# Two of eight cross attention key tiles are projected between the sums, the spread and the first products of the mixer's norm

**Profiler page.** The page is one execution under the profiler, slowest core; times in us unless marked ns, Lnnn a source line. Parts: engine busy times, 40 slices in busy tenths (PEclk is TensorE's granted clock), DMA queues, the critical chain, the costliest instruction groups (busy, mean ns, idle before and its releaser), DMA issues.

```text
span 1644.9 us, 30942 instructions
## 1 busy us (share of the span) xinstructions
PE 1550.9 (94%) x11438; PEld 1371.9 (83%) x11438; DVE 1131.5 (69%) x1901; ACT 797.8 (49%) x1437; POOL 122.5 (7%) x139
## 2 busy tenths in 40 slices
PE   5899998889899999999899999999999889999998
PEld 3688887788688888877786699999898669999997
DVE  5986865554698898888735468885665765577654
ACT  2545553242554545422455557774445455566532
POOL 2000052421000000001000010001000001000000
PEclk8999998899899999999899999999899999999999
DMA  9345510001244544565342045556444214255552
GB/s 365 108 178 178 183 53 1 3 2 65 90 167 165 179 164 162 174 233 205 143 142 65 1 138 188 186 191 211 149 166 141 90 65 131 89 191 190 181 190 90
DMA packets 62956, 230.78 MB, mean 140 GB/s; under 512 B 6800, under 2 KB 8080, under 8 KB 62352
## 3 DMA queue, kind: packets, MB, share of 16 engines
q1 hardware_dynamic: 61408, 223.37, 39.7%
q0 software_dynamic: 1168, 5.80, 1.0%
q10 hardware_dynamic: 288, 0.33, 0.1%
HBM read 228.43 MB, written 1.05 MB: 140 GB/s over the span
## 4 chain that ended last, share of the span: by engine, by line
PE 71%; DVE 7%; ACT 3%; issue 2%; DMA 0%; POOL 0%; DVEq 0%; ACTq 0%; POOLq 0%
PE proj L653 20%; PE proj L655 19%; PE proj L654 19%; DVE w_low L2152 1%; ACT w_high L1639 1%; PE bank L705 1%; PE proj L1134 1%; PE proj L1136 1%; PE bank L912 1%; PE proj L1135 1%; PE bank L1149 1%; PE bank L713 1%; DVE scores L2664 0%; DVE pair_small L2665 0%; PE bank L1230 0%
## 5 line engine op out<-in xcount | busy, mean ns | idle before, releaser
L653 PE MATMUL proj<-h_high,w_high 128*128 128x256 f32 (+1 forms) x1776 | 582.0, 328 | 19.8 <-DVE h_low L2185 13.6
L655 PE MATMUL proj<-h_high,w_low 128*128 128x256 f32 (+1 forms) x1776 | 572.5, 322 | 0.0
L654 PE MATMUL proj<-h_low,w_high 128*128 128x256 f32 (+1 forms) x1776 | 571.1, 322 | 0.0
L2152 DVE TENSOR_TENSOR w_low<-w_raw,w_high 128x1024 fp32r<-128x1024 f32 x322 | 393.3, 1224 | 152.7 <-ACT w_high L1639 151.2
L1639 ACT ACTIVATE w_high<-w_raw 128x1024 fp32r<-128x1024 f32 x322 | 337.8, 1053 | 230.2 <-PE proj L655 226.9
L653 PEld LDWEIGHTS proj<-h_high,w_high 128*128 128x128 f32 x1776 | 337.5, 190 | 56.8 <-issue 18.9
L655 PEld LDWEIGHTS proj<-h_high,w_low 128*128 128x128 f32 x1776 | 338.0, 190 | 25.5
L654 PEld LDWEIGHTS proj<-h_low,w_high 128*128 128x128 f32 x1776 | 337.5, 190 | 26.1
L653 PE MATMUL proj<-act_high,w_high 128*128 128x256 f32 (+1 forms) x608 | 190.2, 313 | 0.2
L655 PE MATMUL proj<-act_high,w_low 128*128 128x256 f32 (+1 forms) x608 | 189.8, 312 | 0.0
L654 PE MATMUL proj<-act_low,w_high 128*128 128x256 f32 (+1 forms) x608 | 189.6, 312 | 0.0
(11 more groups left out here) (411 smaller groups left out, 1900.6 us busy)
## 6 DMA issues: line engine op xcount, KB each, us to landing
w_raw<-w_stream SPq DMA_DIRECT2D x322, 512.0 KB, 3.3
a_ring<-a_stream SPq DMA_DIRECT2D x80, 512.0 KB, 4.1
a_first<-a_head SPq DMA_DIRECT2D x4, 1024.0 KB, 17.9
a_first<-a_stream SPq DMA_DIRECT2D x4, 1024.0 KB, 18.6
x<-x_in SPq DMA_DIRECT2D x1, 2048.0 KB, 10.2
late_tab<-late_tables POOLq DMA_DIRECT2D x1, 1408.0 KB, 6.4
cond_rows<-cond_rows SPq DMA_DIRECT2D x1, 1024.0 KB, 5.5
cond_rows<-cond_rows POOLq DMA_DIRECT2D x1, 1024.0 KB, 5.0
```

Source lines behind the costliest of these rows:

```text
L653: mm(out_, wh, xh, start=first, stop=False)
L654: mm(out_, wh, xl, start=False, stop=False)
L655: return mm(out_, wl, xh, start=False, stop=last)
L2152: v.tensor_tensor(wl(n), RAW[:, n % 4, :], wh(n), ALU.subtract).then_inc(w_low, 1)
```

**Timings so far.**

- median of three runs: 1650.01 us
- profiled execution, its own time: 1646.69 us
- its span: 1644.9 us
- granted TensorE clock, mean over the span: 0.972
- TensorE matmul busy: 1550.9 us (94%)
- VectorE busy: 1131.5 us (69%)
- ScalarE busy: 797.8 us (49%)
- chain that ended last: TensorE 71%, VectorE 7%, ScalarE 3%
- one `split` of a block (w_high, ScalarE): 1053 ns mean, x322
- one `low` of a block (w_low, VectorE): 1224 ns mean, x322

**Reference program.**

```python
def first_block(...):
    ...
        lat = lat + g2 * conv_ffn(modulate(rms_norm(lat, norm2_g[i]), sh2, sc2),
                                  ffn_w_up[i], ffn_conv_w[i], ffn_w_down[i])
    ...
    return rms_norm(lat, final_g)

def second_block(x, mem, ...):
        h = rmsnorm(x, norm_mix_g[l])
        proj = h @ w_in[l]                                  # 1024 -> 3048 columns
        p_qn, p_qr, p_ckv, p_kr, p_qi, p_ki, p_wi, p_qkv = jnp.split(proj, split_at, axis=-1)
        ...
        o_a = dsa_sparse_attention(q_nope, q_rope, c_kv, k_rope, q_idx, k_idx, p_wi, w_uk[l], w_uv[l])
        ...
        o_b = dilated_attention(q_b, k_b, v_b).transpose(0, 2, 1, 3)
        ...
        x = x + heads @ w_out[l]
        hc = rmsnorm(x, norm_cross_g[l])
        m = rmsnorm(mem, norm_mem_g[l])
        qc = (hc @ w_q_cross[l]).reshape(B, S, CROSS_HEADS, CROSS_HEAD_DIM)
        kvc = (m @ w_kv_cross[l]).reshape(B, M, 2, CROSS_HEADS, CROSS_HEAD_DIM)
        ...
```

**Change tried.** The first two key tiles get a stage of their own, `xk0`, which stands ahead of `in2` in the order of the blocks. TensorE projects the first of them after the sums of squares and before the spread, the second after the spread and before the first tiles of `in2`. ScalarE copies the first out ahead of the norm's high parts. It copies the second out behind all eight high parts and two splits of weight blocks. The steps 0 and 1 of `SIDE` no longer have a tile; their index logits and latent queries stay. The amount of computation is the same.

```diff
-          ("ukv_v", 2, 8), ("out1", 8, 8), ("up1", 44, 44), ("dn1", 24, 8), ("in2", 22, 22), ("in2_v", 4, 2), ("xk", 8, 8),
+          ("ukv_v", 2, 8), ("out1", 8, 8), ("up1", 44, 44), ("dn1", 24, 8), ("xk0", 2, 2), ("in2", 22, 22),
+          ("in2_v", 4, 2), ("xk", 6, 6),
...
 # TensorE
             norm_sum("mix", 1, 0)
             norm_sum("final1", 0, 2)
+            pe.wait_ge(n_lo, NORM_S0["mem"] + KC)
+            tile(B0["xk0"], T0["xk0"], CTX, SEQ)
             pe.wait_ge(n_std, NORM_I["mix"] + 2)
             for c, x in ((10, CTX), (8, LAT)):
                 for t in range(2):
                     o = BK[0][:, x.start + t * P:x.start + (t + 1) * P]
                     last = mm(o, STD[:, c + t:c + t + 1].to_broadcast([P, P]), ID[:], start=True, stop=True)
             last.then_inc(n_bc, 2)
+            tile(B0["xk0"] + 1, T0["xk0"] + 1, CTX, SEQ)
...
             for j in range(SIDE):
-                if j < 8:
-                    if j == 0:
-                        pe.wait_ge(n_lo, NORM_S0["mem"] + KC)
-                    tile(B0["xk"] + j, T0["xk"] + j, CTX, SEQ)
-                else:
+                if 2 <= j < 8:
+                    tile(B0["xk"] + j - 2, T0["xk"] + j - 2, CTX, SEQ)
+                elif j >= 8:
                     moving("xv", HH, HL, 0, (j - 8,), 2, 4)
...
 # ScalarE
             f(STD[:, 2:4], STD[:, 16:18], ACT.Sqrt, scale=1.0 / D, bias=col("eps")).then_inc(n_root, 1)
+            def early_key(m):
+                done(T0["xk0"] + m)
+                f(KCR[:, m, :], PL[(T0["xk0"] + m) % 2][:, 0:SEQ], ACT.Copy).then_inc(tile_out, 1)
+
+            early_key(0)
             norm_high("mix")
+            split(B0["xk0"] + lead("xk0"))
+            split(B0["xk0"] + 1 + lead("xk0"))
+            early_key(1)
             for m in range(22):
                 split(B0["in2"] + m + lead("in2"))
...
             for j in range(SIDE):
-                if j < 8:
-                    split(B0["xk"] + j + lead("xk"))
-                    done(T0["xk"] + j)
-                    f(KCR[:, j, :], PL[(T0["xk"] + j) % 2][:, 0:SEQ], ACT.Copy).then_inc(tile_out, 1)
-                else:
+                if 2 <= j < 8:
+                    split(B0["xk"] + j - 2 + lead("xk"))
+                    done(T0["xk"] + j - 2)
+                    f(KCR[:, j, :], PL[(T0["xk"] + j - 2) % 2][:, 0:SEQ], ACT.Copy).then_inc(tile_out, 1)
+                elif j >= 8:
...
 # VectorE
             two_norms()
+            low(B0["xk0"] + lead("xk0"))
+            low(B0["xk0"] + 1 + lead("xk0"))
...
             for j in range(SIDE):
-                low((B0["xk"] + j if j < 8 else B0["xv"] + j - 8) + lead("xk"))
+                if j >= 2:
+                    low((B0["xk"] + j - 2 if j < 8 else B0["xv"] + j - 8) + lead("xk"))
                 index_sum(4 + j)
```

More of the change, by code:

```diff
@@ L218, in lay_out @@
               blocks(a["mla_w_out"][0]), blocks(a["ffn_w_up"][1][:, ffn_cols]), blocks(a["ffn_w_down"][1], 2),
-              blocks(w_in2), moving(w2[:, 2536:3048]), blocks(kvc[:, :1024]), moving(kvc[:, 1024:]),
+              blocks(kvc[:, :256]), blocks(w_in2), moving(w2[:, 2536:3048]), blocks(kvc[:, 256:1024]), moving(kvc[:, 1024:]),
               blocks(a["w_out_2"][0]), blocks(a["w_q_cross_2"][0]), blocks(a["w_o_cross_2"][0]), blocks(a["w_up_2"][0]), blocks(a["w_down_2"][0])]
```

**Effect.** About level: a run takes 0.29% more time than it did.

The changed kernel takes 1652.12 us in the median of 14 runs (1650.77 to 1655.34), the kernel before 1647.55 us in 14 runs (1645.3 to 1650.83). The ratio is 1.0029, with a 95% interval of 1.0021 to 1.0037: 3.5 to 6.1 us slower. The profiled execution has a span of 1651.4 us (1644.9 before) at the same mean granted clock, 0.972. TensorE is 3.4 us busier with the same 11438 matmuls: more of them ran at the lower clock.

What follows compares the result with a forecast made beforehand. TensorE was taken to bound the kernel on both sides of the pause, a chain of small steps within it. With 4.3 us given and 2.9 to 6 taken, it chose 1 us slower: 1651 us, range 1645 to 1657.

Steps and rivals of the forecast that it cites:

- 1 us slower: Whole kernel: 4.3 us gained against 2.9 to 6 lost, between 1.4 us faster and 1.7 slower, taken as 1 slower.
- The gain of the side steps: Side steps: two tiles of 2.9 us leave, about 0.7 us a step of relu round trips appears; gain about 4.3 us.
- The first key tile's overrun: Pause before the spread: the tile takes 2.9 to 5.1 us against 1.8 us of factor work; spread ends between 1166 and 1169.
- The late bank of the second key tile: Mixer's first two tiles: bank copied out 8.2 us after the spread, TensorE idle about 4 us, delay 2.9 to 6 us.
- such a fall: Mixer's first two tiles: the idle stretch may bring the lower clock back; no separate size given.
- The other side: Pause and side steps: full clock through spread and chunks, round trips hidden, ending at about 1646 us; faster given 0.10.

**Why the time fell inside the range although the loss was too small.**

**The main cause.** The change moved the projections of two key tiles into and behind the pause of the mixer's norm, and costs 4.8 us (ratio 1.0029, interval 3.5 to 6.1 us), mainly because the release of what the mixer's second tile needs was put behind the whole of the norm. ScalarE works in order: it wrote all eight high parts, then split two weight blocks, then copied the second key tile out. TensorE works in order too, and its list has the second mixer tile after three chunks (nine matmuls) of the first. So it stood still for 4.3 us in the middle of the pair, the mixer's first two tiles. Two things held it, and they came 0.06 us apart: the bank, free when the copy ended at 1176.95 us, and the weights, whose low part ended at 1177.01. With the copy alone made earlier the ratio stayed at 1.0030 (1.0019 to 1.0041), with the weights alone at 1.0029 (1.0017 to 1.0041); with both it fell to 0.9980 (0.9966 to 0.9994), some 8 us less than the change and less than the kernel before. In one profile of each this accounts for 6.1 us: 4.3 up to the end of the pair, 1.6 behind the mixer's last tile, where the lower clock lasted 3.4 us instead of 6.8, and 0.2 in the rest. The other 2 us are within the intervals of the two ratios and not explained. With the first key tile alone moved the ratio was 0.9995 (0.9984 to 1.0005), with the second alone, whose late copy held TensorE idle for 2.5 us, 1.0024 (1.0015 to 1.0034).

**The forecast.** 1651 us, 1645 to 1657, with no change beyond 0.3% as the likeliest. The time is 1652.12 and the ratio 1.0029, slower and just inside 0.3%. The net of "1 us slower" was too small by nearly 4 us. That the time still stands only 1.1 us from 1651 is in part luck: the forecast was counted from 1650.01, the median of three executions of the kernel before, and 14 executions give 1647.55.

**The gain of the side steps** was put at 4.3 us: two tiles of 2.9 us less 0.7 us a step of round trips. It measured 4.7 us with both tiles gone and 2.0 with one, so the sum was 0.4 us low. The steps left without a tile follow each other in 1.1 to 1.2 us where a step with one takes 4.1, and only one wait of TensorE for a relu, 0.71 us, shows in them.

**The first key tile's overrun** was put at 0 to 3 us of delay of the spread. It measured 1.5 us to the first normed chunk. Some 16 of its 24 matmuls ran at the lower clock, which lasted from 1163.8 to 1167.2 us, and the full clock came back before the spread, which then took 0.91 us instead of 2.09 and paid part of it back. In the profiles of the two kernels where the lower clock lasted longer in the pause, it was 3.1 us. That this tile pays for itself isn't shown: moved alone it gave a ratio of 0.9995 (0.9984 to 1.0005).

**The late bank of the second key tile** was seen: a copy some 8.2 us behind the spread, an idle stretch of about 4 us and a delay of 2.9 to 6 us (2.7 to 5.9 by its own numbers, 1178.6 to 1181.8 us against 1175.9). Measured: the copy ended 8.0 us behind the first normed chunk, the idle stretch was 4.3 us. But the forecast named the bank alone. The weights of the second mixer tile, equally late, were not named, and the run with the key tile's copy alone made earlier (ratio 1.0030, idle stretch 4.3 us) shows that freeing the bank by itself brings nothing.

**What failed in the sum** is the price of the clock. The pair was forecast to end with 36 matmuls at full clock behind the idle stretch, 2.9 to 6 us late. TensorE went on inside the forecast's bounds, but 39 matmuls were left (of 48, nine were done, as the second tile runs two chunks behind the first and not three), 0.35 us more. It ended 6.3 us late, as the granted clock fell to 0.50 (1.2 GHz) just after TensorE started again and stayed there from about 1177.4 to 1180.9 us, which cost 1.7 us. The forecast had mentioned such a fall and put it into no bound; it only leaned to 1 us slower for it, where the middle of its bounds is 0.15. And a second fall was in no term at all: behind the mixer's last tile TensorE waits 2.0 us for a square of ScalarE (1.7 before), and where the kernel before kept the full clock the changed one was at 0.50 for 6.8 us, which cost 3.4 us. With that stretch filled by the first block of values, the clock stayed at 1.00 in the profile and the stretch took 5.8 us instead of 9.7; the ratio was 1.0016 (1.0003 to 1.0028) beside 1.0029 (1.0021 to 1.0037), two intervals that overlap. The Trainium skill's page "TensorE: Matmul & The Clock Gate" says in "Part 1: The HAM clock gate" that the default state of the clock is the throttled one and that activity releases it, and that the moment of a change varies from run to run of one kernel. The profiles here agree as far as one execution of each kernel can: in and behind the pause the full clock came back only while TensorE ran matmuls back to back, and the lower clock lasted 3.4 us in the changed kernel and 6.8 us in the kernel with only the copy made earlier, whose work is the same up to there.

**Why the change brings the second fall is open.** It came in five of the eight profiled kernels: in all that had a key tile behind the spread and the idle stretch behind the mixer unfilled. It didn't come in the kernel before, nor with the first tile alone. With one profile of each kernel, chance of the execution isn't excluded either. The length of the idle stretch doesn't decide it: with the second tile alone it was 1.7 us as before, and the clock fell all the same.

**The other side** was put at 1646 us, with the clock at full through the pause. No profile showed that. The kernel that did come below the one before had both the copy and the weights made earlier, and the lower clock in the pause nonetheless, for 6.8 us.

**What to carry to other kernels.**

When work is put into a pause of one engine, follow what it holds until it is released: here the second key tile's product cost TensorE nothing (from the first normed chunk to the pair's second copy it took 8.9 us with that product, where copy and weights came early, and the same 8.9 us with the first key tile alone), while the copy that frees its bank and the weight block of the next tile sat behind the norm in ScalarE's order, and TensorE stood idle for 4.3 us. Look for every condition of the next instruction before moving one, as two gates that open together hide each other; of the runs that kept both key tiles there and opened gates, only the one with both gates opened came below the kernel before (ratio 1.003 to 0.998). The Trainium skill's page "Perfetto Trace Analysis" advises under "Matmuls" to rotate independent matmul groups through different PSUM banks, so that the evacuation of one overlaps the next group's matmuls; here two banks in rotation didn't do that where the evacuation stood behind other work in its engine's order: with the weights made early, TensorE still waited 3.4 us for the copy.

**What the runs showed of the hardware.**

Where TensorE stood still for 4.3 us, the granted clock fell from 1.00 to 0.50 about 0.3 us after it had started again, and came back 3.4 us later. It was at 1.00 through the idle stretch itself. Behind an idle stretch of 1.7 to 2.0 us the clock fell in some kernels (2.0 us in the changed one, 1.7 with the second tile alone) and not in others (1.7 us in the kernel before and with the first tile alone). What a stretch at the lower clock costs depends on where it lies. Before, the clock was at 0.50 from 1292 to 1295 us in the steps of the dilated attention, and the time from the table load to the first copy of cross values was 39.94 us there, the same 39.94 us in the changed kernel, without it, and 39.94 us with the first tile alone, with 6.8 us of it. From 1140 to 1330 us the clock was at 0.50 for 13.7 us in the kernel before as in the changed one; but before, 10.2 us of that began at 1162.1 us, and part of them passed while TensorE waited for the norm's factors and chunks.
